# A hybrid decoder trunk on one core: the normalised rows h2 kept in SBUF instead of PSUM, and two more PSUM banks for TensorE

## The edit

h2, a [128, 1024] float32 tensor, is allocated in SBUF instead of PSUM. The two PSUM banks that it had are added to the list of banks, so that the matmuls of mixer and routing take turns over five banks instead of three, with one more kept for the attention outputs as before. No instruction is added or removed.

```diff
         dg = sb("dg", [P, 8, P])
 
+        h2 = sb("h2", [P, D])
         u_rows, v_rows = sb("u_rows", [P, U_RING, D]), sb("v_rows", [P, V_RING, D])
...
         acc = ctx.enter_context(nc.psum_tensor("acc", [P, D], fp32))
-        h2 = ctx.enter_context(nc.psum_tensor("h2", [P, D], fp32))
-        BANKS = 4
+        BANKS = 6
         banks = [ctx.enter_context(nc.psum_tensor(f"bank{i}", [P, 512], fp32)) for i in range(BANKS)]
```

## What the kernel has to compute

```python
def peer_ffn(h, w_q, sub_keys, u_tab, v_tab):
    def block(xb):                       # 128 tokens
        q = (xb @ w_q).reshape(Tb, PEER_HEADS, 2, half)
        s = jnp.einsum('thpd,pkd->thpk', q, sub_keys)
        ...                              # top 16 per head: eidx, and gates g
        u = u_tab[eidx]                  # 128 rows of 1024 floats per token
        v = v_tab[eidx]                  # and as many of v
        a = jax.nn.gelu(jnp.einsum('thkd,td->thk', u, xb), approximate=False)
        return jnp.einsum('thk,thkd->td', g * a, v)

x = x + mixed
x = x + peer_ffn(rms_norm(x, norm2_w[l]), peer_w_q[l], peer_sub_keys[l], peer_u[l], peer_v[l])
```

## The kernel as it stood

| | |
|---|---|
| time, median of 3 runs | 3278.81 us (3278.05 to 3287.96) |
| profiled execution | 3271.59 us, span 3269.8 us |
| busy, share of the span | PE 2586.3 us (79%), DVE 2434.6 (74%), POOL 2081.0 (64%), ACT 807.6 (25%) |
| first 250 us | PE 206.35 us busy, POOL 1.00, DMA share 0.24 |
| 480 us to 3270 us | DMA share 0.98 to 1.00, 384 to 398 GB/s in stretches of 370 to 420 us |
| matmuls of L461 and L470 (x1792, x1280) | PE idle before them 3.3 and 3.6 us in total |

### One profiled run, no edit

How to read it: one execution, slowest core, us unless ns; L and a number is a source line. 1 busy time by engine, 2 the same in 40 slices (tenths; PEclk the granted TensorE clock), 3 DMA queues, 4 the chain that set the end, 5 groups by cost and what they waited for, 6 DMA issues and landing times. The chain is left out here.

```text
span 3269.8 us, 30190 instructions
## 1 busy us (share of the span) xinstructions
PE 2586.3 (79%) x8860; PEld 1538.2 (47%) x8860; DVE 2434.6 (74%) x5632; ACT 807.6 (25%) x1860; POOL 2081.0 (64%) x2059
## 2 busy tenths in 40 slices
PE   8877677898897786887888687889888697666657
PEld 7766433665464442564455342566556352222212
DVE  2324997768878998759777999768876999666664
ACT  2521222234321122133321122224431122111111
POOL 0001577657775777667675677766776677777776
PEclk9859899999898899998789799999899899988999
DMA  5104999999999999999999999999999999999999
GB/s 188 52 14 161 345 409 409 407 377 386 384 373 368 381 400 403 411 412 407 357 388 411 365 405 409 403 412 380 384 362 411 358 401 394 409 409 409 409 409 352
DMA packets 311314, 1187.52 MB, mean 363 GB/s; under 512 B 34544, under 2 KB 34544, under 8 KB 298352
## 3 DMA queue, kind: packets, MB, share of 16 engines
q0 software_dynamic: 294912, 1073.87, 83.8%
q1 hardware_dynamic: 16240, 111.72, 8.6%
HBM read 1183.36 MB, written 2.10 MB: 363 GB/s over the span
## 5 line engine op out<-in xcount | busy, mean ns | idle before, releaser
L751 PE MATMUL acc<-v_rows,diag 128*128 128x512 f32 x2728 | 1441.8, 662 | 539.5 <-DMA v_rows<-expert_v,idx 465.5
L1413 DVE CUSTOM_DVE_ANT_0 u_rows<-u_rows,h 128x1024 f32<-128x1024 f32 x1024 | 1231.5, 1215 | 415.2 <-DMA u_rows<-expert_u,idx 413.6
L1474 POOL DMA_INDIRECT u_rows<-expert_u,idx x1024 | 1047.8, 1023 | 680.7 <-DVE idx L1378 316.8
L1487 POOL DMA_INDIRECT v_rows<-expert_v,idx x1024 | 1030.5, 1006 | 450.5 <-issue 258.6
L751 PEld LDWEIGHTS acc<-v_rows,diag 128*128 128x128 f32 x2728 | 522.5, 207 | 1256.6 <-issue 1067.1
L1431 DVE SCALAR_TENSOR_TENSOR X<-v_rows,wgt,X 128x1024 f32<-128x1024 f32 x342 | 439.0, 1284 | 67.9 <-DMA v_rows<-expert_v,idx 61.5
L1029 ACT ACTIVATE diag<-consts,wgt 128x128 f32<-128x128 f32 x682 | 252.3, 394 | 715.7 <-PE acc L751 528.2
L461 PE MATMUL bank<-HT,w_ring 128*128 128x256 f32 x1792 | 417.0, 389 | 3.3 <-DVE HT L1037 3.3
L461 PEld LDWEIGHTS bank<-HT,w_ring 128*128 128x128 f32 x1792 | 352.7, 197 | 98.0 <-issue 46.7
L470 PE MATMUL bank<-w_ring,HT 128*128 128x256 f32 (+1 forms) x1280 | 277.6, 374 | 3.6 <-ACT arena L762 3.6
L762 ACT ACTIVATE arena<-bank 128x256 f32<-128x256 f32 (+4 forms) x304 | 113.3, 383 | 630.6 <-DVE arena L1352 222.5
(11 more groups left out here) (186 smaller groups left out, 2011.8 us busy)
## 6 DMA issues: line engine op xcount, KB each, us to landing
w_ring<-weights SPq DMA_DIRECT2D x100, 1024.0 KB, 8.0
u_rows<-expert_u,idx POOLq DMA_INDIRECT x1024, 7.9
v_rows<-expert_v,idx POOLq DMA_INDIRECT x1024, 7.9
X<-in_x SPq DMA_DIRECT2D x2, 1024.0 KB, 6.4
out<-X SPq DMA_DIRECT2D x4, 512.0 KB, 6.5
n2w_wide<-parameters SPq DMA_DIRECT2D x2, 512.0 KB, 7.9
params<-parameters SPq DMA_DIRECT2D x2, 412.0 KB, 7.7
consts<-constants SPq DMA_DIRECT2D x1, 749.5 KB, 6.4
```

Source lines behind the costliest of these rows:

```text
L751: last = T.matmul(acc[:, at_h], diag[:, i % DIAG_RING], v_rows[:, t % V_RING, at_h], start=(at_t == 0), stop=(t == max(q for q in range(t ...
L1413: made(V.tensor_tensor_reduce(out=rows_u, in0=rows_u, in1=h2[:], scale=1.0, scalar=0.0, op0=ALU.mult, op1=ALU.add, accum_out=dots[:, b % 2 ...
L1474: pool.indirect_dma_start(out=u_rows[:, s % U_RING, :], out_offset=None, in_=u_dram, in_offset=bass.IndirectOffsetOnAxis(ap=idx[:, n % 2, ...
L1487: pool.indirect_dma_start(out=v_rows[:, t % V_RING, :], out_offset=None, in_=v_dram, in_offset=bass.IndirectOffsetOnAxis(ap=idx[:, t // PE ...
```

## A guess before measuring

From 312 us POOL's gathers set the pace, 2540 of 2950 us. Gathers grow 385 us; POOL's waits absorb 130 and a longer run a little, leaving about 235, less 5 for banks: 3510 us, range 3390 to 3650.

## Measured

The kernel now needs 3.1% more time.

With h2 in SBUF and six banks the kernel takes 3384.6 us (median of 10 runs, 3369.46 to 3403.5) against 3280.6 us (median of 10, 3274.89 to 3289.57) for the kernel before, measured beside it: a ratio of 1.0314, 95% interval 1.029 to 1.0339. It is 104 us slower; forecast were 3510 us, in a range from 3390 to 3650.

The account below looks back on a forecast made before the run.

Parts of the forecast that it names:

- The mechanism: Products of L1413: with two SBUF inputs, DVE and a gather on POOL shut each other out, as at L1431.
- how much the gathers grow: POOL's 2048 gathers: share 0.42 falls into products, 0.6 us wait each, 510 us, of which three quarters, 385 us, were taken.
- the yardstick of the sums into X: At L1431 the same reckoning gave 195 us where gather means showed 160, so three quarters of the products' estimate was taken.
- the longer run: After the first gather: a longer run thins the products out a little, so fewer gathers are held; about 20 us less.
- What POOL's waits absorb: POOL's 250 us of waits would take up some 130 us of the longer gathers.
- The banks: First 312 us, before POOL gathers: five banks shorten PE's waits of 3.3 and 3.6 us, giving back perhaps 5 us.
- The rival: Fused product fetches its second input without shutting POOL out, banks shorten the first stretch: 3265 us; chance of faster 0.05.
- a slower product: Products on DVE: the prediction had them stay near 1.2 us, as L1431 takes 1.28; no separate chance given.
- reads of h2 from SBUF as such: Follow-up rival at the products: a second input from SBUF alone costs, POOL near 2320 us, ratio 1.025 or more; no chance.
- another order of bank use: Follow-up rival: PE or ACT work runs ahead and delays expert sums; with four banks ratio at most 1.015; no chance given.

## Afterwards

### Why the direction was right and the size wrong

**The main cause.** The kernel became slower because each of the 1024 fused products now reads both inputs from SBUF, and a gather (the POOL instruction that makes the descriptors of an indirect DMA) that starts inside such a product is held until the product is over. Over the run POOL's 2048 gathers took 2324.6 us instead of 2078.3, and POOL had only 113.5 us of waits to give against these 246.3. With h2 in SBUF and the banks left at four the kernel took 3409.78 us, 1.0404 times the kernel before; with every second product reading h2 from SBUF, 1.0188 times; and with products of a copy of h2 in SBUF and one in PSUM (the gathered rows waited for, but left out of the product), 1.0008 times, with the gathers back at 2075.7 us. The Trainium skill, "SBUF — State Buffer", section "Who interferes with whom", says the same of the pair of engines: a DVE instruction with two SBUF inputs contends with a GpSimd instruction that reads SBUF, and one with a single SBUF input, outside the 2-port perf modes, doesn't. The traces agree: with h2 in PSUM 866 gathers started inside a product and lost 2.4 us in all, with h2 in SBUF it was 962 gathers and 328.6 us; one that started 0.60 us into a product took 1.43 us instead of 0.94. A gather has its indices (idx) in SBUF; that it is the reading of these which is held is inferred.

**The mechanism was read rightly from one pair of instructions.** The kernel before already had such instructions, the 342 sums into X, and a gather that began inside one took 1.99 us. That was enough to see what would become of 1024 more. The prediction had the two engines shut each other out, and only one direction shows: in the kernel after, the 778 products that started while a gather was running took 1.222 us on average, the other 246 took 1.219, and none took over 1.3.

**The step that failed: how much the gathers grow.** The prediction let 0.42 of the 2048 gathers (860) fall into a product, with 0.6 us lost each, took three quarters of that by the yardstick of the sums into X, and came to 385 us, less some 20 for the longer run. It left the time that the sums into X already cost as it was. The gathers grew by 246 us. For every gather of both traces I looked at whether a product or a sum was running 0.13 us after the gather's start (the offset at which the held ones fit: a gather that is held ends 0.81 us after the DVE instruction, and 0.94 - 0.81 = 0.13), and summed its time above 0.937 us:

| DVE instruction running | before: gathers, us lost | after: gathers, us lost |
|---|---|---|
| product | 771, 1.0 | 767, 323.5 |
| sum into X | 306, 136.8 | 257, 54.5 |
| all others, or none | 971, 23.0 | 1024, 28.3 |
| all | 2048, 160.8 | 2048, 406.3 |

The share was right: in the kernel before, 866 gathers (0.42) started inside a product. Two other things were missed. First, the starts aren't spread evenly over an instruction, and a late start costs next to nothing. Of the 866 gathers 269 started 1.0 us or more into a product of 1.2 us; with the remainders that each of the 866 had, counted to 0.81 us after the product's end, the trace of the kernel before gives an estimate of 340 us and not 385. In the kernel after it is 455 of 962, and the products cost 323 us. Second, and this is the larger part, a hold moves the gathers behind it. A gather that was held ends about 0.8 us after the product and the next starts 0.3 us later, 1.1 us after the product and so almost at the end of the 1.28 us sum that often runs there. In one such case of the kernel after, a gather started 1.11 us after the end of a product, 0.21 us before the end of the sum, and lost 0.1 us. Of the gathers that start inside a sum into X, 84 of 329 did so 1.0 us or more into it before, and 244 of 357 after; 120 of these 244 came directly behind a gather that had been held. The sums into X therefore hold gathers up by 82 us less than they did. The prediction left the loss at the sums as it was and added that at the products in full, and so counted a part of the waiting twice.

**What POOL's waits absorb was nearly right**: 130 us forecast, 113.5 measured. They came out of the waits for a free u buffer (111.6 us down to 16.0) and for a free v buffer (180.7 down to 111.6), less 63.6 us more of issue time ahead of gathers that no longer waited. The prediction's terms add up to a loss of 230 us (385 - 130 - 20 - 5), and the measured ones to 117 (246 - 113 - 15, the difference between the spans of the two profiled executions; the medians differ by 104). The miss of 113 is the growth of the gathers, 119 us too high with the 20 taken off, and 10 us too little for the banks; the waits, 17 us too high, made up for a part of it.

**The banks were put too low**: 5 us forecast in the stretch before the first gather, where POOL has nothing to do. The first gather came 15.5 us sooner, and on one chip the kernel with six banks took 3389.42 us where the one with four took 3409.78. With four runs each that 20 us is rough. The forecast looked at PE's idle time ahead of the two largest groups of matmuls only (3.3 and 3.6 us), and smaller groups gained more: ahead of the 128 matmuls of nkT with arena PE sat idle for 28.3 us before, for 23.3 with h2 in SBUF and four banks, and for 5.0 with six. In the first 250 us PE got through 1073 matmuls instead of 1006, at a granted clock of 0.84 of full speed instead of 0.81, so that the 15.5 us can't be put down to shorter waits alone. How the rest of the 20 us comes about wasn't tried.

**The rival** that the fused product would leave POOL alone is refuted by the 323.5 us lost inside products; being faster or the same had a chance of 0.11 in all, and neither came. The other rivals, a slower product, reads of h2 from SBUF as such, and another order of bank use, are refuted by the 7 ns that a product grew, by the ratio of 1.0008 with products that read h2 from SBUF and have one operand in PSUM, and by the ratio of 1.0404 with the banks left at four.

### What to carry to other kernels

Where GpSimd issues gathers at nearly the rate that sets the pace, count the DVE instructions that read two tensors from SBUF: each can hold a gather up, and one operand in PSUM avoids it, even at the price of two PSUM banks. Check this in a trace by laying the timelines of both engines beside each other: undisturbed gathers all have one length (0.94 us here), and held ones end at a fixed distance after a DVE instruction (0.8 us). To size it, take from the trace where in the instruction each gather starts, and not half the instruction's length; here that gives 340 us instead of 385. Then expect less still where other instructions already hold gathers up: a hold moves the gathers behind it, and 82 us of the old losses went away, so that 246 us were left.

### What the hardware showed that was not expected

A held gather doesn't always get in when the first DVE instruction ends. Timelines of DVE and of POOL in the kernel after:

```profile
838.90 1.21 DVE L1412 CUSTOM_DVE_ANT_0 u_rows<-u_rows,h 128x1024 f32<-128x1024 f32 x1
840.04 0.07 DVE L1412 DVE_READ_ACCUMULATOR2_ANT dots<- 128x1 f32 x1
840.04 1.27 DVE L1430 SCALAR_TENSOR_TENSOR X<-v_rows,wgt,X 128x1024 f32<-128x1024 f32 x1
841.24 1.21 DVE L1412 CUSTOM_DVE_ANT_0 u_rows<-u_rows,h 128x1024 f32<-128x1024 f32 x1
```

```profile
839.05 4.21 POOL L1486 DMA_INDIRECT v_rows<-expert_v,idx  x1 [1.39 <-PE acc L750]
843.57 0.94 POOL L1473 DMA_INDIRECT u_rows<-expert_u,idx  x1 [0.30 <-issue]
```

The gather ends at 843.26, 0.81 us after the end of the third instruction in a row with two SBUF inputs (841.24 + 1.21 = 842.45), and so was held through all three; the trace has three gathers of over 4 us. All three started inside the first of a product, a sum and a product in close succession. The Trainium skill, "SBUF — State Buffer", section "Summary: rules for kernel authors", lets the second to issue block until the first finishes; this gather was held longer than that. In the kernel before, where products had h2 in PSUM, the longest gather was 1.997 us. Each of the three instructions began before the one ahead of it was over (840.04 against 838.90 + 1.21 = 840.11). That isn't enough, however: 164 other held gathers of this trace had the next such instruction begin 0.06 to 0.08 us before the end of the one that held them, and got in after it. What decides between getting in and being passed over was not tried.
